# Folded query tiles in the prompt attention, and the high half of the keys copied on the chip from the third pair on

**Profile.** One profiled execution on the slowest core, in us unless ns is written; L12 is line 12 of the kernel. 1 busy time (PEld: TensorE's weight loads), 2 busy tenths in 40 slices (PEclk: granted clock), 3 DMA queues, 4 the chain that ended last, 5 costly groups with the idle time before them and its releaser, 6 DMA issues. The chain is left out here.

```text
span 889.1 us, 16691 instructions; the slowest of 8 cores (865.8 to 889.1 us)
## 1 busy us (share of the span) xinstructions
PE 831.2 (93%) x6482; PEld 744.4 (84%) x6482; DVE 518.8 (58%) x1082; ACT 386.3 (43%) x661; POOL 300.6 (34%) x282
## 2 busy tenths in 40 slices
PE   2989999999999999999799999997879999999997
PEld 2889999989999989999566666664779999999997
DVE  4685005566551055878785799887654766553341
ACT  3663316356455324557442343342344454543320
POOL 1775126665442002333332345763000544320000
PEclk9999999999999999999796899998978888889999
DMA  6753474877878940547799857989696465556620
GB/s 158 222 169 107 107 202 132 227 202 216 227 204 220 275 134 22 135 128 214 199 230 250 179 114 154 186 256 313 221 301 225 181 222 199 216 203 225 224 92 25
DMA packets 111390, 167.05 MB, mean 188 GB/s; under 512 B 11004, under 2 KB 89820, under 8 KB 103904
## 3 DMA queue, kind: packets, MB, share of 16 engines
q1 hardware_dynamic: 82180, 134.38, 51.0%
q10 hardware_dynamic: 26060, 23.14, 10.8%
q0 software_dynamic: 3072, 8.46, 4.0%
HBM read 131.83 MB, written 42.48 MB: 196 GB/s over the span
## 5 line engine op out<-in xcount | busy, mean ns | idle before, releaser
L983 PE MATMUL proj_bank<-all_slot_w_hi_even,all_slot_x_hi 128*128 128x256 f32 (+1 forms) x416 | 123.0, 296 | 18.9 <-DVE all_slot_x_lo L773 16.5
L576 ACT ACTIVATE all_slot_y<-proj_bank,all_slot_rstd 128x256 f32<-128x256 f32 (+1 forms) x128 | 60.4, 472 | 175.6 <-PE proj_bank L985 151.4
L704 POOL TENSOR_TENSOR proj_head_rstd<-proj_head_sum,proj_minus_half 128x4 f32<-128x4 f32 (+1 forms) x70 | 76.8, 1098 | 121.2 <-DVE proj_head_sum L725 120.1
L985 PE MATMUL proj_bank<-all_slot_w_hi_even,all_slot_x_lo 128*128 128x256 f32 (+1 forms) x416 | 117.8, 283 | 0.0
L984 PE MATMUL proj_bank<-all_o_room_w_lo_even,all_slot_x_hi 128*128 128x256 f32 (+1 forms) x416 | 117.6, 283 | 0.0
L1275 POOL TENSOR_TENSOR proj_room_acc<-proj_room_pt,proj_room_acc 128x512 f32<-128x512 f32 (+1 forms) x63 | 77.1, 1238 | 77.4 <-ACT proj_room_pt L1248 47.4
L983 PEld LDWEIGHTS proj_bank<-all_slot_w_hi_even,all_slot_x_hi 128*128 128x128 f32 x416 | 79.1, 190 | 23.5 <-issue 16.9
L1926 POOL TENSOR_TENSOR all_slot_r<-all_slot_r,fin_rstd 128x264 f32<-128x264 f32 x32 | 44.4, 1394 | 135.0 <-ACT all_slot_r L1905 135.0
L984 PEld LDWEIGHTS proj_bank<-all_o_room_w_lo_even,all_slot_x_hi 128*128 128x128 f32 x416 | 79.3, 191 | 0.0
L985 PEld LDWEIGHTS proj_bank<-all_slot_w_hi_even,all_slot_x_lo 128*128 128x128 f32 x416 | 78.8, 189 | 0.0
L983 PE MATMUL proj_bank<-all_slot_w_hi_odd,all_slot_x_hi 128*128 128x256 f32 x256 | 73.7, 288 | 0.0
(11 more groups left out here) (316 smaller groups left out, 2577.5 us busy)
## 6 DMA issues: line engine op xcount, KB each, us to landing
all_slot_raw<-in_w_late SPq DMA_DIRECT2D x36, 1024.0 KB, 5.6
all_slot_w_raw<-in_w_units ACTq DMA_DIRECT2D x40, 256.0 KB
scratch_kt<-all_slot_z_two SPq DMA_DIRECT2D x37, 256.0 KB
all_early_first<-in_x_tiles SPq DMA_DIRECT2D x16, 512.0 KB, 4.5
scratch_pages<-all_early_first SPq DMA_DIRECT2D x32, 256.0 KB
out_v<-all_slot_y SPq DMA_DIRECT2D x54, 128.0 KB
all_slot_ka<-scratch_kt SPq DMA_DIRECT2D x8, 704.0 KB, 11.6
scratch_kt<-all_early_first SPq DMA_DIRECT2D x17, 256.0 KB
```

Of the source, the lines that this page charges most:

```text
L576: act.activation(y[0:n, j % Y_SLOTS, :], banks[bank[j]][0:n, 0:UCOLS], ACT.Copy, scale=rstd[0:n, t:t + 1]).then_inc(z_out, 1)
L704: pool.tensor_tensor(head_rstd[0:n, m % 2, :], head_sum[0:n, m % 2, :], minus_half[0:n, :], ALU.pow)\
L983: pe.matmul(out, hi, w1, start=(k == 0), stop=False)
L985: mm = pe.matmul(out, lo, w1, start=False, stop=(k == KC - 1))
```

**Starting point.**

- time, median of 3 runs: 886.06 us (877.36 to 886.32)
- the profiled execution: 890.9 us, span 889.1 us (core 7, the slowest; the others 865.8 to 887.0)
- mean granted TensorE clock: 0.938 on core 7, 0.941 to 0.981 on the others
- PE busy, share of the span: 831.2 us, 93%
- DVE: 518.8 us, 58%
- ACT: 386.3 us, 43%
- POOL: 300.6 us, 34%
- DMA: 167.05 MB, mean 188 GB/s
- attention stage (first to last score matmul of core 7): 426.4 to 607.4 us

**Reference program.**

```python
# group A, heads of 64, c = cumsum(log-forget) per head
s = q @ k.T * scale + c[:, None] - c[None, :]
p = softmax(where(kpos <= qpos, s, NEG_INF));  o = p @ v
# group B: three branches (w, d) = (128, 1), (512, 4), (2048, 16)
seen = (dist >= 0) & (dist <= w) & (dist % d == 0)
o_wd = softmax(where(seen, q @ k.T * scale, NEG_INF)) @ v   # merged by their softmax sums
```

**Modification.** The queries of a core are now two runs of 128: one parity of a 256-token block counted from the start of the prompt, and one of the mirrored block counted from its end. The keys are ordered so that the first eight tiles (six in group B) hold all keys that the lower 128 queries can see, and the upper tiles are scored against the upper 128 queries only, four tiles to a step. A group A pair has six steps where it had eight, a group B pair five where it had six. A further row of the operands bars the lower queries' unseen keys. From the third pair on ScalarE copies the high keys from `kb` into `ka`, four pieces a pair, during the steps of the pair before; the load of that half is dropped. In group A the lower steps' sums of both heads are GpSimd's, where VectorE had one head's. The core of the diff:

```diff
 B_TILES = -(-(BLOCK + 128 + (SEQ - BLOCK - 128) // 2) // P)
+HALF = OWN
+LOWER_TILES, LOWER_B = 8, 6
+OWN_TILES = (0, LOWER_TILES)
+B_SET = (*range(LOWER_B), *range(LOWER_TILES, LOWER_TILES + B_TILES - LOWER_B))
...
-PAIR_STEPS = [-(-n // 2) for n in PAIR_TILES]
+PLANS = [[(tuple(range(2 * i, 2 * i + 2)), OWN) for i in range(lower // 2)]
+         + [(tuple(range(t, min(t + 4, tiles))), P) for t in range(lower, tiles, 4)]
+         for lower, tiles in ((LOWER_TILES, A_TILES), (LOWER_B, B_TILES))]
+PAIR_STEPS = [len(PLANS[n // PAIRS]) for n in range(HEAD_PAIRS)]
...
+def low_blocks(n):
+
+    g, found = n // PAIRS, []
+    for b in range(LOW_BLOCKS):
+        for z in range(2):
+            for q, tiles in enumerate(((LOWER_TILES, A_TILES), (LOWER_B, B_TILES))[g]):
+                if b * 512 < tiles * P:
+                    found.append((z, q, b, b * 512, min(512, tiles * P - b * 512)))
+    return found
+
+
+LOW = [low_blocks(n) for n in range(HEAD_PAIRS)]
...
+def load_low_row(queue, operands, part, dram, sem):
+
+    to, first, w = ((operands[1], 0, SEQ), (operands[3], 2 * SEQ, OWN), (operands[4], 2 * SEQ, OWN))[part]
+    queue.dma_start(to[LOW_ROW, :, :].bitcast(F32), dram["low_rows"][:, first:first + 2 * w].rearrange("a (z t) -> a z t", z=2))        .then_inc(sem, 16)
...
+    if g == 0 and n < SLOTS:
+        for part in range(3):
+            load_low_row(sp, operands, part, dram, sem)
...
-SCORE_LOADS = 5
+SCORE_LOADS, COPIED_FROM, COPIES = 5, 2, 4
...
-    for part in range(2):
+    for part in range(0 if n < COPIED_FROM else 1, 2):
         sp.dma_start(ka[part * HD:(part + 1) * HD, :, 0:w].bitcast(F32), by_head(dram["kt"][g, p // 2, :, part, p % 2, 0:w]))\
             .then_inc(sem, 16)
...
     def tiles_of(n, s):
-        return range(2 * s, min(2 * s + 2, PAIR_TILES[n]))
+        return PLANS[group(n)][s][0]
+
+    def width_of(n, s):
+
+        return PLANS[group(n)][s][1]
+
+    def seen_at(n, s):
+
+        whole = [PLANS[group(n)][i] for i in range(s) if group(n) == 1 or i in (0, LOWER_TILES // 2)]
+        return sum(len(tiles) * w for tiles, w in whole)
+
+    def sums_of(n, s, z, i):
+
+        w = width_of(n, s)
+        to, part = acc[:, n % 2, z, :], pt[:, i % P_SLOTS, :]
+        if w == OWN:
+            return [(to, part)]
+        if len(tiles_of(n, s)) == 1:
+            return [(to[:, P:OWN], part[:, 0:P])]
+        upper, parts = to.rearrange("p (a q) -> p a q", a=2)[:, :, P:OWN], part.rearrange("p (a b q) -> p a b q", a=2, b=2)
+        return [(upper, parts[:, :, b, :]) for b in range(2)]
 
     def last_index(n):
         return 2 * STEP_BASE[n + 1]
 
     def by_vector(i):
 
-        n, _s = STEPS[i // 2]
-        return i % 2 == 1 and (group(n) == 0 or n == HEAD_PAIRS - 1)
+        n, s = STEPS[i // 2]
+        return i % 2 == 1 and (group(n) == 0 and s >= LOWER_TILES // 2 or n == HEAD_PAIRS - 1)
 
     def masked_by_vector(i):
 
         n, s = STEPS[i // 2]
-        return group(n) == 1 or s < BLOCK // (2 * P)
+        return group(n) == 1 or s in (0, LOWER_TILES // 2)
 
...
+        def copy_keys(n, s):
+
+            slot, w = n % SLOTS, -(-PAIR_TILES[n] // COPIES) * P
+            if s == 0:
+                act.wait_ge(low_loaded[slot], low_loads(n))
+            first, end = s * w, min((s + 1) * w, PAIR_TILES[n] * P)
+            act.activation(ka[slot][0:HD, :, first:end], kb[slot][0:HD, :, first:end].bitcast(F32), ACT.Copy).then_inc(copied, 1)
...
+            if COPIED_FROM <= n + 1 < HEAD_PAIRS and s < COPIES:
+                copy_keys(n + 1, s)
...
-                to = acc[:, n % 2, z, 0:w]
                 pool.wait_ge(exped, i + 1)
                 if s == 0 and n >= 2:
                     pool.wait_ge(den_done, n - 1)
                 if s > 0:
                     added_by(pool, i - 2)
-                    pool.tensor_tensor(to, pt[:, i % P_SLOTS, 0:w], to, ALU.add).then_inc(added, 1)
+                    *first, (to, part) = sums_of(n, s, z, i)
+                    for upper, half in first:
+                        pool.tensor_tensor(upper, half, upper, ALU.add).then_inc(half_added, 1)
+                        halves += 1
+                        pool.wait_ge(half_added, halves)
+                    pool.tensor_tensor(to, part, to, ALU.add).then_inc(added, 1)
                 else:
-                    pool.tensor_copy(to, pt[:, i % P_SLOTS, 0:w]).then_inc(added, 1)
+                    pool.tensor_copy(*sums_of(n, s, z, i)[0]).then_inc(added, 1)
...
-            if group(n) == 0 and b > 0:
+            if n == 1 and k == 0:
+                dve.memset(piece_max[:, :, :, 0, LOW_BLOCKS // 2:], -3e38).then_inc(spare_set, 1)
+            if group(n) == 0 and first != q * LOWER_TILES * P:
                 dve.tensor_reduce(piece_max[:, n % 2, z, q, b:b + 1], bank[:, 0:w], AX_X, ALU.max).then_inc(maxed, 1)
             else:
-                dve.tensor_tensor_reduce(bank[:, 0:w], bank[:, 0:w], barred[group(n)][:, q, first:first + w], 1.0, -3e38,
...
-                              seen[group(n)][:, s * QUART:s * QUART + w], ALU.add).then_inc(masked, 1)
+                              seen[group(n)][:, seen_at(n, s):seen_at(n, s) + w], ALU.add).then_inc(masked, 1)
...
         def add_up(S):
             n, s = STEPS[S]
-            i, w = 2 * S + 1, len(tiles_of(n, s)) * OWN
-            to = acc[:, n % 2, 1, 0:w]
+            i = 2 * S + 1
             dve.wait_ge(exped, i + 1)
             if s == 0:
                 if n >= 2:
                     dve.wait_ge(den_done, n - 1)
-                dve.tensor_copy(to, pt[:, i % P_SLOTS, 0:w]).then_inc(added_there, 1)
+                dve.tensor_copy(*sums_of(n, s, 1, i)[0]).then_inc(added_there, 1)
             else:
                 added_by(dve, i - 2)
-                dve.tensor_tensor(to, pt[:, i % P_SLOTS, 0:w], to, ALU.add).then_inc(added_there, 1)
+                *first, (to, part) = sums_of(n, s, 1, i)
+                for upper, half in first:
+                    dve.tensor_tensor(upper, half, upper, ALU.add).then_inc(half_there, 1)
+                    halves[0] += 1
+                    dve.wait_ge(half_there, halves[0])
+                dve.tensor_tensor(to, part, to, ALU.add).then_inc(added_there, 1)
...
+                if n >= COPIED_FROM:
+                    pe.wait_ge(copied, copies_before(n + 1))
...
             for k, t in enumerate(tiles_of(n, s)):
-                out = s_ps[i % S_BANKS][:, k * OWN:(k + 1) * OWN]
-                pe.matmul(out, ka[slot][:, z, t * P:(t + 1) * P], qa[slot][:, z, :], start=True, stop=False)
-                mm = pe.matmul(out, kb[slot][0:r, z, t * P:(t + 1) * P], qb[slot][0:r, z, :], start=False, stop=True)
+                w = width_of(n, s)
+                out = s_ps[i % S_BANKS][:, k * w:(k + 1) * w]
+                pe.matmul(out, ka[slot][:, z, t * P:(t + 1) * P], qa[slot][:, z, OWN - w:OWN], start=True, stop=False)
+                mm = pe.matmul(out, kb[slot][0:r, z, t * P:(t + 1) * P], qb[slot][0:r, z, OWN - w:OWN], start=False, stop=True)
             mm.then_inc(scored, 1)
...
-                    mm = pe.matmul(o_ps[n % 2][z * HD:(z + 1) * HD, 0:OWN], v[slot][:, t, z * HD:(z + 1) * HD],
-                                   pt[:, (2 * S + z) % P_SLOTS, k * OWN:(k + 1) * OWN],
+                    w = width_of(n, s)
+                    mm = pe.matmul(o_ps[n % 2][z * HD:(z + 1) * HD, OWN - w:OWN], v[slot][:, t, z * HD:(z + 1) * HD],
+                                   pt[:, (2 * S + z) % P_SLOTS, k * w:(k + 1) * w],
...
     block, odd = divmod(core, 2)
-    tokens = np.arange(SEQ)
-    start = BLOCK * block
-    inside = (tokens >= start) & (tokens < start + BLOCK)
-    near = (tokens >= start - 128) & (tokens < start)
+    tokens, low, high = np.arange(SEQ), HALF * block, SEQ - HALF * (block + 1)
     same = tokens % 2 == odd
-    rank = np.where(inside & same, 0, np.where(inside, 1, np.where(near, 2, np.where(same & (tokens < start), 3, 4))))
-    return np.lexsort((tokens, rank))
+
+    def within(first):
+        return (tokens >= first) & (tokens < first + HALF)
+
+    def near(first):
+        return (tokens < first) & (same | (tokens >= first - P))
+
+    left = ~(within(low) | within(high))
+    below = left & (tokens < low)
+    rank = np.where(below & near(low), 0, np.where(below, 1, np.where(left & near(high), 2, 3)))
+
+    def ranked(*ranks):
+        return np.concatenate([tokens[left & (rank == r)] for r in ranks])
+
+    beside = (LOWER_TILES - LOWER_B) * P
+    spare = ranked(1)[beside:]
+    first = np.concatenate([ranked(0), spare, ranked(2, 3)])[:(LOWER_B - OWN_T) * P]
+    wanted = [t for t in ranked(2) if t not in set(first)]
+    others = [t for t in ranked(3) if t not in set(first)]
+    rest = [*ranked(1)[:beside], *others]
+    second, last = rest[:beside], wanted + rest[beside:]
+    assert len(wanted) <= (B_TILES - LOWER_B - OWN_T) * P
+    return np.concatenate([tokens[within(low) & same], tokens[within(low) & ~same], first, second,
```

(47 more changed lines are left out.)

105 lines of the change are left out of this document (63 added, 42 removed).

**Predicted.** TensorE with the pair loads was taken to bound group A, VectorE group B; four pairs at 4.8 us and four at 3.4 make 33, less about 9, so 886 becomes 862 us, range 847 to 880.

**Outcome.** Run time went down by 3.1%.

| | before | after |
|---|---|---|
| time, median of 4 runs | 885.04 us (877.36 to 886.32) | 852.79 us (852.10 to 867.06) |
| ratio of after to before | | 0.9687, 95% interval 0.9618 to 0.9756 |
| profiled execution, span | 890.9, 889.1 us | 853.3, 851.5 us |
| attention stage, first to last score matmul, mean of the eight cores (least to most) | 177.7 us (172.2 to 181.0) | 152.2 us (148.4 to 156.2) |
| rest of the span behind it | 265.1 to 268.2 us on cores 2 to 5, 279.2 to 281.7 on cores 0, 1, 6, 7 | 265.4 to 271.1 us on all cores |

The kernel is 3.1% faster. The predicted 862 us lies 9 us above the measured time. In some executions of any of these kernels the cores of one die show a lower clock and take longer, which is where the high ends of some ranges come from; the ratios leave these out.

The account below looks back on a forecast made before the run.

Parts of the forecast that it names:

- What bounds the stage: Attention stage: TensorE with the pair loads bounds group A (TensorE busy 42.87 of 45 us), VectorE group B (27.26 of 31 us).
- Score matmuls at half the columns: Group A, TensorE: 32 score matmuls per pair halve, saving 1.9 us a pair if time follows columns.
- its danger: Group A: 128-column score matmuls cost twice the 256-column time, 3.8 us more a pair; kernel 890 us; within 1% had 0.12.
- Value products: Group A, TensorE: four steps' worth of value products halve, saving 2.0 us a pair.
- Fewer rough scores: Group A, TensorE: 4 of 16 low scores of 512 columns dropped per pair, twice 0.12 us each.
- The dropped key load: Group A: one of four key loads of about 1 MB dropped per pair, so the loads shrink along with TensorE's work.
- The sums moved to GpSimd: Lower steps: GpSimd takes sums of 1.30 us; two per step stay near TensorE's own 2.4 us.
- VectorE's shorter work in group B: Group B: columns of masks and masked maxima fall from 2816 to 2176 a head, saving 3.4 us a pair.
- The sum: Attention stage: four pairs at 4.8 and four at 3.4 make 33 us, all on the path; about 9 taken back.
- split sums: Attention stage: splitting the upper sums in two costs time, one of four items together taking about 9 us back.
- a lower clock: A lower clock costs time, one of four items together taking about 9 us back.
- late loads: Loads landing late for the sample stage cost time, one of four items together taking about 9 us back.

**Why the prediction came out near, and which of its steps failed.**

The main cause of the gain is that the attention stage became 25.5 us shorter (177.7 to 152.2 us, mean of the eight cores of one profiled execution each). Two halvings carry most of it: the value products of the upper key tiles run over 128 queries instead of 256, and the lower 128 queries' rough scores and their maxima stop at the keys that these queries can see. With the value products alone made wide again the stage took 158.5 us; with the rough scores alone over all keys again it took 192.4 us and the kernel 898.6, 1.3% slower than before the change. So without the cut in rough scores the folding would have been a loss. The parts don't add up to 25.5, since these two kernels also changed TensorE's clock.

On a core whose clock held (core 3) the seven intervals between two pairs' ends became 23.3 us shorter. Of these the value products account for 8.1 us (put back, the intervals grew by that), the rough scores for about 7, by estimate from their 1.2 and 1.4 us a pair below, and the score matmuls for under 1. The other 7 to 8 us are not assigned: VectorE's shorter masks and the steps that fell away were not put back by themselves, and the moved sums and the dropped load left this core's group A intervals as they were.

Step by step:

- **What bounds the stage** (TensorE and the loads in group A, VectorE in group B): nearly. At the full clock all three were close in group A before (of 30 us, TensorE 28.2 and VectorE 27.3 busy, DMA 0.98); the prediction read a stretch at a granted clock of 0.77, in which TensorE's share is inflated. In group B VectorE led, 32.2 of 35 us, with TensorE at 31.5, and wide value products cost a group B pair 0.9 us after the change: TensorE was hardly behind.
- **Score matmuls at half the columns, 1.9 us a group A pair, 7.6 us of the sum: failed.** At 128 columns they started 0.11 us apart, at 256 0.12 us, and cut down to 64 columns still 0.11 us; with three of four widened back to 256 the stage took 151.6 us. The term was worth about 0.3 us a pair. The prediction had named as its danger that a narrow matmul of this kind could cost more than a wide one; it costs the same. What it has is a floor, 0.11 us at the full clock and 0.21 us at half. The value products did halve: 16 instructions of 128 columns take 1.09 us, eight of 256 took 1.08. Their weights have 64 columns where the scores' have 128, which fits a floor set by the weights; but their operands are also of another type, and no run changed one without the other. The Trainium skill, in "TensorE: Matmul & The Clock Gate", section "LDWEIGHTS (loading the stationary operand)", puts a weight load at its columns divided by 1.2, in nanoseconds: for 128 columns an estimate of 107 ns, for 64 columns 53. The scores' 0.11 us at the full clock agree, and the value products' spacing of about 0.06 us does not contradict it; at half clock the scores are 0.21 us apart, twice that figure.
- **Value products, 2.0 us a group A pair: nearly right**, 1.7 us measured, and 0.9 us a group B pair.
- **Fewer rough scores, 1.0 us of TensorE a group A pair: right as work, but the larger effect was missing.** Put back, they cost 1.2 us a group A pair and 1.4 us a group B pair where the clock held, 10 us in all by estimate; and some 30 us more through the clock, whose mean in the stage fell from 0.89 to 0.76. This was the largest effect found, and no term of the sum had it.
- **The dropped key load: on the path at one place.** With it put back (and the copies on ScalarE left out) the kernel took 857.6 us, 4.8 more, and the stage 155.9 us: on five of eight cores TensorE waited 2.0 to 5.8 us for the next pair's keys, once.
- **The sums moved to GpSimd: no cost, as said, but no gain either.** Back on VectorE the stage took 151.6 us.
- **VectorE's shorter work in group B, 3.4 us a pair:** the interval fell by 2.5 us (19.1 to 16.6). The wide value products' 0.9 us and the rough scores' 1.4 us a pair account for most of that, so that little is left for the masks.
- **The sum, 33 us, less 9 for split sums, copies, a lower clock and late loads, makes 24; the stage gave 25.5. That these lie so close is in part luck.** The 7.6 us of the narrow scores, of which about 1 came, were not among the costs named, and what stood in for them was not in the sum: before the change the clock fell again in group A on six of eight cores, and after it on none, which is 5.8 us in the mean of the cores (their intervals added up to 140.3 us, to 134.5 on the two cores whose clock held). Of the named costs the lower clock is there, in the first pair: half clock lasted on core 3 from about 434 into the window of 470 to 480 us, instead of to about 447, and from the stage's start to the first pair's reciprocal it took 44.9 us in the mean of the cores instead of 42.1, with two steps less to do. Late loads for the sample stage did not show: behind the last scores it took 265 to 271 us, and 265 to 268 before on the cores at the full clock.

The spans of the two profiles differ by 37.6 us and the medians by 32, more than the stage's 25.5. In the profiled execution before, four cores ran the final stage at a granted 0.81 and took about 280 us behind the attention stage, the other four about 267 us at 1.00; after the change all took about 267. No run shows these 13 us to be the change's own: the kernel with only the sums moved back had an unchanged attention stage and still took 865.3 us, through 0.81 on the same four cores. Four executions of the kernel before in which every core's mean clock was 0.96 or more took 876.0, 882.0, 882.5 and 883.3 us, four of the kernel after 852.1 to 854.8 us: 28 us remain in the mean, which is what the ratio of 0.9687 says (0.0313 × 885 = 28), and close to the stage's 25.5. The Trainium skill (same page, "Seeing it yourself") tells of a peak-current limit that takes a whole die to 13/16 of the clock once three of its cores run dense matmuls, and 13/16 is the 0.81 seen here; but in the traces cores 0 and 1 had it while 2 and 3 stood at 1.00, and likewise 6 and 7 against 4 and 5. When it comes, no run here settles: it was there in the profiles of the kernel before, of the moved sums and of the 64-column scores on four cores, with the wide values on all eight, and not in the other four. Some core had a mean clock under 0.95 in 10 of 14 executions of the kernel before that were run beside the experiments, in 1 of 5 of the kernel after, but in all 4 with the sums moved back; so whether the change makes it rarer stays open.

Also open is what holds the clock at half in the attention stage. The same page says, in "What's actually happening", that "the default state is throttled, and activity releases the throttle". In the changed kernel, though, core 3 was shown busy for all of 450 to 470 us and stood at 0.50, and with the rough scores back core 0 was busy 20.00 of 20 us at 0.50. More can be said of where the clock falls: behind a wait of TensorE. At the start of the stage it fell at a wait of about 4 us. Within group A, in the kernel before, TensorE waited twice on each core 1.3 us for the maximum of a rough score, and at or within 3 us behind 11 of these 16 waits the clock fell; with the rough scores back it fell within 3 us behind 14 of 16; in the changed kernel no such wait was over 0.8 us and the clock did not fall again there. With three of four score matmuls wide, and with the load put back, it fell at waits of 1.5 to 5.8 us for keys. It is the single wait that goes with the falls and not the sum: waits for a maximum came to 13.4 us on core 3 with the rough scores back, to 4.3 in the changed kernel and to 9.4 in the kernel before, which had the best mean clock of the three. That the cut in rough scores gained through these waits is thus read from the traces and not shown by a run of its own: none took them away by themselves, and 5 of the 16 before brought no fall.

**What to carry to other kernels.**

Before halving the columns of a matmul, look what its starts are apart now: where matmuls with 128 columns of weights already start 0.11 us apart at the full clock, fewer columns bought nothing here, while the products with 64 columns of weights did shrink. Read which engine leads only from a stretch at the full clock, and compare kernels stage by stage, core by core, with the clock beside them: here the time alone would have blamed 12 us on moved sums that cost nothing. What a piece of helper work costs can be several times its own length, once TensorE's clock answers to it: some 10 us of rough scores cost 40. So look at TensorE's longest single waits and at the clock right behind them, and not at the sum of its waits.

**What the runs showed of the hardware.**

- Score matmuls with 128x128 weights started 0.11 us behind one another at the full clock and 0.21 us at half, at 64 columns (full clock) and at 128, and hardly later at 256 (0.12 and 0.21).
- At or within 3 us behind a single wait of TensorE of 1.3 us the granted clock fell to 0.50 in 25 of 32 cases in two kernels; in the kernel whose longest such wait was 0.8 us it did not fall in the rest of group A on any of eight cores.
- A granted clock of 0.81 held through the window of 660 to 780 us on two cores of a die with the other two at 1.00; what lies behind the attention stage then took 279 to 283 us instead of 265 to 272.
- TensorE shown as busy for 20.00 of 20 us stood at 0.50 granted throughout: 88 instructions where the changed kernel, at 1.00, had 156.
